# X by ScalarE's queue, the last norm added on chip, and a new timetable in a two-stream decoder trunk

### What does this kernel compute?

```python
def rms_norm(x, g):
    return x * lax.rsqrt(jnp.mean(x * x, axis=-1, keepdims=True) + 1e-6) * g

def swiglu(x, w_gate, w_up, w_down):
    return (jax.nn.silu(x @ w_gate) * (x @ w_up)) @ w_down

for layer in range(2):
    f = swiglu(rms_norm(h, norm_ffn[layer, 0, 0]), ...)
    h = h + 0.5 * rms_norm(f, norm_ffn[layer, 0, 1])
    m = mixer[layer](rms_norm(h, norm_mix[layer, 0]))
    h = h + rms_norm(m, norm_mix[layer, 1])
    f = swiglu(rms_norm(h, norm_ffn[layer, 1, 0]), ...)
    h = h + 0.5 * rms_norm(f, norm_ffn[layer, 1, 1])
```

### Which lines change?

ScalarE's program issues the transfers of X: out at step j = 1 of the tile's last FFN (`leave`), in at step j = 6 (`enter`). GpSimd's program no longer does. In the last tile of each stream, VectorE and GpSimd add the scaled FB to X on chip, as every other norm does, and ScalarE writes X to the output in eight chunks; the accumulating DMA is left out there. The four lists that order the engines' steps are all new; PE_RUNS began `3, 1, 6, 1, 45` and begins `33, 1, 4, 1, 5` now.

```diff
+LEAVE_AT = 1
+ENTER_AT = 6
 PE_RUNS = (
-    3, 1, 6, 1, 45, 19, 24, 5, 4, 11, 4, 4, 12, 1, 2, 4, 2, 4, 2, 3, 2, 1, 4, 3, 2, 1, 2, 4, 4, 4, 4, 2, 1, 7, 1, 9,
...
+    33, 1, 4, 1, 5, 4, 4, 11, 4, 1, 16, 8, 4, 8, 8, 3, 8, 1, 8, 12, 2, 3, 10, 1, 2, 4, 2, 4, 2, 3, 2, 1, 4, 3, 2, 1,
...
@@ scalar_program
+    def leave(i, k):
+        for c in range(4):
+            act.wait_ge(g["xn"], 48 * i + 40 + 2 * c + 2)
+            K.act.e.dma_start(out=K.outT[:, halves(c), k * T:(k + 1) * T],
+                              in_=X[:, halves(c), :]).then_inc(K.xout[s][c // 2], 16)
+            yield
+
+    def enter(i, k):
+        for c in range(4):
+            act.wait_ge(K.xout[s][c // 2], 32 * (i + 1))
+            K.act.e.dma_start(out=X[:, halves(c), :],
+                              in_=K.xT[:, halves(c), k * T:(k + 1) * T]).then_inc(K.xin[s][c // 2], 16)
+            yield
...
         for j in range(NFF):
+            if early and j == LEAVE_AT:
+                yield from leave(i, NS * i + s)
+            if early and j == ENTER_AT:
+                yield from enter(i, NS * (i + 1) + s)
...
         if not last:
             yield from squares_of_residual()
+        elif not early:
+            for c in range(NCH):
+                wait_residual(act, g, n.up("xres"))
+                K.act.e.dma_start(out=K.outT[:, c, (NS * i + s) * T:(NS * i + s + 1) * T],
+                                  in_=X[:, c, :]).then_inc(K.xout[s][c // 4], 16)
+                yield
@@ vector_program, ffn
-        if last:
+        if early:
             yield from norm_last(16 * f + 8)
         else:
             yield from norm_out(K.CG, 16 * f + 8, 4.0 * EPS)
@@ gpsimd_program
-        for c in range(4):
-            wait_residual(pool, g, n["xres"] - 7 + 2 * c)
-            wait_residual(pool, g, n["xres"] - 6 + 2 * c)
-            pool.wait_ge(g["xn"], 48 * i + 40 + 2 * c + 2)
-            p.dma_start(out=K.outT[:, halves(c), k * T:(k + 1) * T], in_=X[:, halves(c), :]).then_inc(K.xout[s][c // 2], 16)
-            yield
-        if i + 1 < NI:
-            for c in range(4):
-                pool.wait_ge(K.xout[s][c // 2], 32 * (i + 1))
-                pool.wait_ge(g["hid"], (4 * i + 3) * NFF + 2)
-                p.dma_start(out=X[:, halves(c), :],
-                            in_=K.xT[:, halves(c), (k + NS) * T:(k + NS + 1) * T]).then_inc(K.xin[s][c // 2], 16)
-                yield
+        if i + 1 == NI:
+            yield from adds()
+            return
```

More of the change, by code:

```diff
@@ L48 @@
 PE_RUNS = (
[3 rows of a table removed]
[3 rows of a table added]
     1, 1, 1, 1, 1, 1, 1, 1, 1, 1, 1, 1, 1, 1, 1, 1, 1, 1, 1, 1, 1, 1, 1, 1, 1, 1, 1, 1, 1, 1, 1, 1, 1, 1, 1, 1, 1, 1,
     1, 1, 1, 1, 1, 1, 1, 1, 1, 1, 1, 1, 1, 1, 1, 1, 1, 1, 1, 1, 1, 1, 1, 1, 1, 1, 1, 1, 1, 1, 1, 1, 1, 1, 1, 1, 1, 1,
[34 rows of a table removed]
[41 rows of a table added]
 )
 ACT_RUNS = (
[24 rows of a table removed]
[25 rows of a table added]
 )
 DVE_RUNS = (
[37 rows of a table removed]
[42 rows of a table added]
 )
 POOL_TURNS = (
-    "22222222222222222222222222222222222222222200002222222222222111122220200202222222222222222222222121211222222222"
-    "22200202022222222222222222222222222212121212222220000000000000000000020020020020000000000222200202020000112121"
-    "00002222222222112112112112211211121111111111121121121121212222222111111111100000000110000111111110000000011111"
-    "11100000000000000000000000000000000000000000000000011111111000000001111111111111111111111111111111111111111111"
-    "10000111111110000000011111111000000000000000000000000000000000000000000000000111111110000000011111111111111111"
-    "11111111111111111111111111100001111111100001111111100001111000000000000000000000000000000000000000000001111111"
-    "11111111111111111111111111111111111110000000011111111"
+    "22222222222222222222222222222222222222222002002222222222221111222220200022222222222222222222221121212222222222"
+    "22200200222222222222222222222222222121121222222220000000000000000200000200020020000000000220202020222121121222"
+    "22222221212111212112112112112111111111111211221121122222211110000000000001111111100000000111111110000000000000"
+    "00000000000000000000000000011111111000000001111111111111111111111111111111111110000111111110000111111110000111"
+    "10000000000000000000000000000000000000000111111111111111111111111111111111111111100000000000011111111000011111"
+    "111000011110000000000000000000000000000000000000000111111111111111111111111111111111111111100001111"
 )
@@ L1223, in sync_program @@
         for c in range(2):
-            sp.wait_ge(K.xout[s][c], 32 * NI)
+            sp.wait_ge(K.xout[s][c], 32 * (NI - 1) + 64)
         for c in range(4):
-            sp.wait_ge(K.acc[s][c], 32 * NI)
+            sp.wait_ge(K.acc[s][c], 32 * (NI - 1))
 def constants(K):
```

### What did one profiled run look like?

How to read it: one execution, slowest core, us unless ns; L and a number is a source line. 1 busy time by engine, 2 the same in 40 slices (tenths; PEclk the granted TensorE clock), 3 DMA queues, 4 the chain that set the end, 5 groups by cost and what they waited for, 6 DMA issues and landing times.

```text
span 4709.3 us, 75566 instructions; the slowest of 8 cores (4688.7 to 4709.3 us)
## 1 busy us (share of the span) xinstructions
PE 4502.5 (96%) x24041; PEld 2070.3 (44%) x24512; DVE 2455.8 (52%) x5021; ACT 1925.3 (41%) x3829; POOL 830.5 (18%) x721
## 2 busy tenths in 40 slices
PE   5978999999999999999999999999999999999998
PEld 2433444444444444444444444444444444444443
DVE  3266543566356276553555536645453756436552
ACT  1166312544154155522525426442352636225441
POOL 1011201435001011400401000230140010004240
PEclk9998999999999999999999999999999999999999
DMA  9977998699646444454556444454645645443554
GB/s 216 237 177 160 227 240 193 176 214 251 179 150 173 138 155 147 126 185 148 145 180 170 153 148 137 146 175 141 169 146 168 170 144 155 146 151 121 166 146 114
DMA packets 249521, 786.87 MB, mean 167 GB/s; under 512 B 27568, under 2 KB 27824, under 8 KB 249136
## 3 DMA queue, kind: packets, MB, share of 16 engines
q1 hardware_dynamic: 206368, 654.58, 44.1%
q0 software_dynamic: 42768, 127.42, 15.9%
HBM read 748.34 MB, written 114.82 MB: 183 GB/s over the span
## 4 chain that ended last, share of the span: by engine, by line
PE 87%; DMA 5%; DVE 4%; issue 2%; ACT 1%; POOL 0%; SPq 0%; DVEq 0%; ACTq 0%; POOLq 0%
PE psall L394 58%; PE psall L459 24%; DMA W<-wdn 2%; PE psall L506 1%; PE psall L531 1%; DVE FB L908 1%; DMA X<-xT 1%; PE psall L408 1%; DVE X L913 1%; PE psall L554 1%; DMA W<-bgu 1%; DMA bdn<-W 1%; PE psall L541 1%; DVE XN L899 1%; DMA W<-wgu 0%
## 5 line engine op out<-in xcount | busy, mean ns | idle before, releaser
L394 PE MATMUL psall<-XN,W 128*128 128x512 bf16 x12556 | 2855.6, 381 | 68.0 <-DVE SG L945 20.6
L394 PEld LDWEIGHTS psall<-XN,W 128*128 128x128 bf16 x12864 | 1252.0, 98 | 1548.9 <-issue 93.7
L459 PE MATMUL psall<-BIG,W 128*128 128x512 bf16 x5494 | 1240.3, 379 | 13.9 <-issue 3.3
L640 ACT ACTIVATE SG<-psall 128x512 f32<-128x512 f32 x704 | 419.8, 597 | 1364.2 <-PE psall L394 1350.9
L945 DVE SCALAR_TENSOR_TENSOR SG<-SG,psall 128x512 f32<-128x512 f32 x704 | 481.1, 684 | 697.8 <-ACT SG L640 695.0
L459 PEld LDWEIGHTS psall<-BIG,W 128*128 128x128 bf16 x5632 | 544.7, 98 | 652.5 <-issue 8.5
L951 DVE TENSOR_TENSOR BIG<-SG,psall 128x512 bf16<-128x512 f32 x704 | 481.8, 684 | 320.9 <-PE psall L394 305.5
L1113 POOL TENSOR_TENSOR X<-X,FB 128x512 f32<-128x512 f32 x160 | 237.5, 1485 | 2291.6 <-DVE FB L908 2288.2
L648 ACT ACTIVATE FB<-psall 128x512 f32<-128x512 f32 x256 | 152.3, 595 | 727.4 <-PE psall L459 727.2
L850 DVE TENSOR_SCALAR NR<-psall 128x128 f32<-128x128 f32 x96 | 27.9, 291 | 755.7 <-PE psall L408 754.9
L1129 POOL TENSOR_TENSOR FB<-FB,MASK 128x1024 bf16<-128x1024 bf16 x128 | 271.3, 2124 | 0.0
(11 more groups left out here) (123 smaller groups left out, 2791.9 us busy)
## 6 DMA issues: line engine op xcount, KB each, us to landing
W<-bgu SPq DMA_DIRECT2D x616, 512.0 KB, 4.0
W<-bdn SPq DMA_DIRECT2D x448, 352.0 KB, 3.0
W<-bmix SPq DMA_DIRECT2D x147, 512.0 KB, 3.7
W<-wgu POOLq DMA_DIRECT2D x88, 512.0 KB, 14.3
bgu<-W SPq DMA_DIRECT2D x88, 512.0 KB, 16.6
W<-wdn POOLq DMA_DIRECT2D x64, 352.0 KB, 14.7
bdn<-W SPq DMA_DIRECT2D x64, 352.0 KB, 12.2
outT<-X POOLq DMA_DIRECT2D x32, 512.0 KB, 9.1
```

What stands on the lines that cost most here:

```text
L394: ins = mm(PS[b], lhsT=W[:, slot, col0 + kc * 128:col0 + (kc + 1) * 128], rhs=src[:, kc, :], start=kc == 0, stop=kc == 7)
L459: ins = mm(PS[b], lhsT=W[:, slot, j * 128:(j + 1) * 128], rhs=K.A[s][:, 11 * half + j, :], start=half == 0 and j == 0, stop=half == 1 and ...
L640: f(out=SG[:, h % 2, :], in_=PS[K.bank_of[s, "gate", h]], func=AF.Tanh, scale=0.5).then_inc(g["tanh"], 1)
```

### What were the times without the change?

| what | value |
|---|---|
| time, median of 3 runs | 4708.27 us (4707.23 to 4711.8) |
| the profiled execution, and the span of its slowest core | 4710.31 us, 4709.3 us |
| TensorE, VectorE, ScalarE, GpSimd busy | 96%, 52%, 41%, 18% |
| TensorE's granted clock | 0.99 on average |
| DMA, GpSimd's queue and the hardware queue, share of 16 engines | 15.9%, 44.1% |
| the chain that ended last, by engine | PE 87%, DMA 5%, DVE 4%, issue 2%, ACT 1% |
| X by GpSimd's queue, 56 issues: us to landing, min, median, max | 4.0, 9.2, 41.6 |

### Did it help?

Change in run time: +0.3%.

The changed kernel is slower: 4723.31 us median against 4710.10 us of the kernel before in the same comparison, a ratio of 1.003 with a 95% interval of 1.0018 to 1.0042. The fastest of its eight executions took 4716.88 us, the slowest of the kernel before 4713.33 us.

What follows compares the result with a forecast made beforehand. With TensorE busy 96% of the span, only its idle time and the tail could be won: 4708 less 17 (start), 2 (tail) and 2 (rest) gives 4687 us, range 4666 to 4707.

Steps and rivals of the forecast that it cites:

- the third: The rest: GpSimd's queue loses X, the timetable is redone, X's issues in ScalarE's stream cost fractions of a microsecond; 2 us gain.
- the strongest way to the other side: ScalarE waits for X's write before reading; both streams' tanh stand, weights eat the start's gain; about 4725 us, slower 0.12.
- The start: TensorE's 29.98 us gap before stream 1's first norm, filled with some 26 us of stream 0's work; 17 us kept.
- The tail: After the last scalings: adds on VectorE cost about 3 us more, but the last plain write goes out at once; gain 2 us.

### Why was the prediction wrong?

It forecast 4687 us as the sum of three gains, and the kernel became slower, 1.003 times the time before (1.0018 to 1.0042).

The main cause is one wait that the change put into ScalarE's stream. ScalarE now issues the read of the next X, and that must wait until the old X is written. In stream 0's first tile, with weights still being cast, the DMA engines are full (share 1.02 and more), the writes took up to 39.0 us to land, and ScalarE stood in its order for 20.07 us with both streams' work behind it; the reads landed late as well, and TensorE lost 8.15 and 11.50 us and part of its clock. With that single turnover back on GpSimd's queue, a core went through the last FFN of that tile in 114.9 us instead of 135.9 us, 21.0 us less, and the kernel took 0.9971 of the time before (0.9929 to 1.0014). GpSimd then stood for the same write for 10.0 us, and nothing waited for GpSimd meanwhile.

The step of the prediction that failed is the third, "X's write and read now stand in ScalarE's stream, a fraction of a microsecond each on an engine that is 41% busy", priced as a gain of 2 us. It counted the issue and put the wait ahead of it at nothing; the runs show a loss of some 21 us in its place. A busy share says how much an engine can take on; it does not say that it may stand still. That GpSimd had idled 12.2 us for X's writes before (five waits) was to be seen in the trace and was not used in the sum. But the trace before did not show the whole price: on GpSimd's queue none of X's writes took longer than 19.2 us on the slowest core, and ScalarE issues its first read 22 us after its first write. Had the writes landed as before, ScalarE would hardly have stood (an estimate from these numbers). That they take up to 39.0 us is new with the change.

The prediction named this very mechanism as the strongest way to the other side, with some 15 us for each stream and an end at 4725 us, close to the 4723.31 us measured; it gave slower a chance of 0.12 only. The closeness is in part luck. It took the 41.6 us of the table before for a write's, and that was a read of X, at stream 1's first turnover; the times to landing on core 6 before, of the writes and then of the reads, are these:

```profile
DMA to landing us min/median/max: 4.0/9.1/19.2
DMA to landing us min/median/max: 6.3/9.2/41.6
```

And only stream 0 stood, once and longer, since by stream 1's turnover at 1187 us the four reads went out in 2.04 us.

How far a stream has come is told below by VectorE's products of the FFN's gate, 88 for each tile, and the end by the middle core, the median of the eight cores' spans.

The start was right in kind and too large. The new order gave a lead of 26.4 us at stream 0's first gate product, as the 26 us of the sum said. The prediction kept 17 us of it. The weights left 6.7 us at the 16th product: TensorE met copies that had not landed (11.5 us of waits from 75 to 96 us), with the DMA engines full. At the end of the first tile nothing was left: with the start alone undone, that is with stream 1's first norm early again, the 88th product came at +16.4 us against before, with the whole change at +17.9 us, and the ratio was 1.0033 (1.0014 to 1.0051). With the first tile's X on GpSimd's queue the same start was worth 5 to 8 us at the end.

The tail was right in kind and too small: the last norm added on chip and written plainly shortened the way from its first matmul to the end from 21.6 to 16.3 us, 5.2 us instead of 2.

The sum that fits: the tail's 5.2 us and the start's 5 to 8 us make about the 10.6 us that the middle core gained with the first turnover mended; unmended, the middle core was 11.9 us later than before, 22.5 us worse (from separate comparisons), which is about what the turnover costs. Everything of the change but its timetable, run with the old lists, stood 18.86 us at the same place; it lost 12.0 us there and ended 7.0 us later than before by the middle core (ratio 1.0053, 1.0016 to 1.009). So the loss does not need the new timetable, though under the new one it is larger (21.0 against 12.0 us). The difference is about that of one wait, of TensorE for ScalarE's squares of the new X (11.50 against 2.77 us); why that wait is longer was not taken apart further.

This wait belongs to the issuing engine by rule: the Trainium skill, "DMA: Bandwidth & Descriptors", section "Anatomy of one DMA — SWDGE (gpsimd) path", says that DMA engines do not wait on semaphores and that the sequencer that issues a transfer does. The trace agrees for ScalarE's queue too, with 20.07 us of ScalarE between two tanh.

### What carries over to other kernels?

Before moving a transfer to another engine's queue, price the semaphore wait ahead of its issue, at the stage where the DMA engines are fullest, and not only the issue: an engine that works in order stands for it with all that is behind. A dependent transfer (write, then read into the same buffer) belongs on an engine that nobody waits for, or far enough behind its condition for the slowest landing seen, with room to spare: on the new queue the last write took 39.0 us where it had taken 16.3. And work pulled forward into a gap is worth only what the next limit, here the landing of weights, lets through; compare positions in the trace further on, not the filled gap.

### What did the runs show of the hardware?

In the full stage, X's four writes of 512 KB landed after 12.9, 24.0 and 39.0 us (min, median, max) on ScalarE's hardware queue in the changed kernel, and after 22.7, 25.6 and 28.0 us on GpSimd's queue with the same lists; in the kernel before, at an equal DMA share, they took 9.2, 11.2 and 16.3 us on GpSimd's queue. With the same lists the median is alike; the last one, which ends the wait, is 11 us later on ScalarE's queue. It is so on each of the eight cores: the last write took 39.0 to 43.5 us there and 21.8 to 29.7 us on GpSimd's queue (read from the records). The reads took 29.1, 37.2 and 46.2 us on ScalarE's queue and 17.9, 19.4 and 21.4 us on GpSimd's. The rows, from the views of these lines on core 0: of the changed kernel (the writes and then the reads), of the one with the first tile's X on GpSimd's queue (the same), and of the kernel before (the writes):

```profile
DMA to landing us min/median/max: 12.9/24.0/39.0
DMA to landing us min/median/max: 29.1/37.2/46.2
```

```profile
DMA to landing us min/median/max: 22.7/25.6/28.0
DMA to landing us min/median/max: 17.9/19.4/21.4
```

```profile
DMA to landing us min/median/max: 9.2/11.2/16.3
```

Why was not tried, but the queues' shares of the 16 engines from 960 to 1060 us narrow it (core 0, after; q0 is GpSimd's queue with the casts, q1 SyncE's, q10 ScalarE's):

```profile
q0 software_dynamic: 2455, 8.86, 56.6%
q1 hardware_dynamic: 2937, 10.70, 31.2%
q10 hardware_dynamic: 2176, 4.19, 14.6%
```

X was pending on ScalarE's queue for 88 of these 100 us, alone there, and got 14.6% of the engines. Its transfers landed one after the other, 7 to 13 us apart; with the first tile's X on GpSimd's queue they landed 2 to 4 us apart once the first had come (core 0, from the records). So what grows on ScalarE's queue is the time to the last of several transfers, and that one ends the wait.

The Trainium skill, "DMA: Bandwidth & Descriptors", section "Queues, rings and completion order", says that each DMA engine takes turns between the queues that have work. The first write fits that: alone on its queue it did not stand behind the casts (12.9 against 22.7 us). The last write and all reads fared worse than behind the casts, so turns alone don't tell how large a queue's share is; here it was 14.6%.

A wait of TensorE cost somewhat more than its length here. The granted clock is 0.84 from 1010 to 1060 us, a mix of its two levels of 1.2 and 2.4 GHz, and was 1.00 there before; ahead of the fall TensorE had idled for ScalarE. After the two waits the 47 matmuls from 1013.21 us took 11.99 us and the four from 1058.72 us took 1.89 us, where the 0.22 us each of a full stretch would make 10.3 and 0.9 us. That is some 2.7 us on top of the 19.7 us of the waits, an estimate from these rows; together they are close to the 21.0 us that the turnover cost in the median core.
